# Activated and weighed expert dots: groups of 8 instead of 16 in three of four halves

### Which function is being tuned?

```python
        eidx = jnp.take_along_axis(cidx, fi, axis=-1)
        g = jax.nn.softmax(fv, axis=-1)
        act = jax.nn.gelu(jnp.einsum('thkd,td->thk', u[eidx], xb).astype(jnp.float32), approximate=False)
        return jnp.einsum('thk,thkd->td', (g * act).astype(xb.dtype), v[eidx])
```

### Which lines change?

`GROUP` is handed to `Experts` for the first three halves; the last half uses `GROUP_LAST`, which is unchanged. In the three halves Gelu and the multiplication by the gates act on 8 columns at a time instead of 16. The group's size also enters `need` (how far U must be ahead of a step of V) and `ready` (the earliest step at which ACT may build a diagonal).

```diff
 UR, VR, DR = 5, 4, 4
 UR2, VR2 = 1, 14
-GROUP = 16
+GROUP = 8
 GROUP_LAST = 8
```

### Where does the old version spend its time?

The page is one execution under the profiler, slowest core; times in us unless marked ns, Lnnn a source line. Parts: engine busy times, 40 slices in busy tenths (PEclk is TensorE's granted clock), DMA queues, the critical chain, the costliest instruction groups (busy, mean ns, idle before and its releaser), DMA issues. The chain is left out here.

```text
span 5600.6 us, 50189 instructions
## 1 busy us (share of the span) xinstructions
PE 4332.7 (77%) x15868; PEld 2654.2 (47%) x15868; DVE 3537.3 (63%) x7830; ACT 1211.6 (22%) x3035; POOL 2473.7 (44%) x2215
## 2 busy tenths in 40 slices
PE   7955876568677999589687777978678798767777
PEld 6334765543333665263344566554344476323333
DVE  4055638866678546686676857966677754855544
ACT  2042311121332112120432311121142201111111
POOL 0000010166555544546565322455555553477776
PEclk9975987689788999799798888988889899878889
DMA  4311631389787887789889955688878798799999
GB/s 141 118 60 39 242 122 51 124 291 356 255 278 268 313 297 271 272 303 382 287 300 326 342 191 196 209 288 321 309 268 276 268 359 278 245 365 409 409 409 365
DMA packets 579390, 1484.67 MB, mean 265 GB/s; under 512 B 60104, under 2 KB 251176, under 8 KB 572616
## 3 DMA queue, kind: packets, MB, share of 16 engines
q0 software_dynamic: 307200, 1115.82, 55.2%
q1 hardware_dynamic: 258968, 331.39, 17.8%
q10 hardware_dynamic: 12960, 34.26, 1.6%
HBM read 1435.37 MB, written 45.93 MB: 264 GB/s over the span
## 5 line engine op out<-in xcount | busy, mean ns | idle before, releaser
L2720 PE MATMUL duo<-vring,diag 128*128 128x512 f32 (+1 forms) x2976 | 1529.5, 664 | 397.5 <-DMA vring<-in_peer_v,eidx 175.0
L2592 POOL DMA_INDIRECT uring<-in_peer_u,eidx x981 | 1136.3, 1158 | 1111.3 <-DVE uring L2628 660.8
L2673 POOL DMA_INDIRECT vring<-in_peer_v,eidx x1024 | 1129.5, 1103 | 1077.9 <-PE duo L2720 475.5
L2720 PEld LDWEIGHTS duo<-vring,diag 128*128 128x128 f32 (+1 forms) x2976 | 597.0, 210 | 1207.3 <-issue 972.7
L2628 DVE SCALAR_TENSOR_TENSOR uring<-uring,xr 128x1024 f32<-128x1024 f32 x795 | 959.2, 1220 | 214.6 <-DMA uring<-in_peer_u,eidx 188.7
L688 PE MATMUL duo<-wx,xT 128*128 128x512 f32 (+3 forms) x1440 | 606.0, 579 | 33.6 <-PEq L132 33.6
L2753 DVE SCALAR_TENSOR_TENSOR x_tok<-vring,wt,x_tok 128x1024 f32<-128x1024 f32 x296 | 384.8, 1300 | 103.3 <-DMA vring<-in_peer_v,eidx 77.8
L2701 ACT ACTIVATE diag<-ident,wt 128x128 f32<-128x128 f32 x728 | 269.9, 395 | 734.2 <-PE duo L2720 656.0
L688 PEld LDWEIGHTS duo<-wx,xT 128*128 128x128 f32 (+1 forms) x1440 | 240.0, 178 | 386.8 <-issue 384.7
L2628 DVE SCALAR_TENSOR_TENSOR uring<-uring,duo 128x1024 f32<-128x1024 f32 x201 | 245.2, 1221 | 268.9 <-DMA uring<-in_peer_u,eidx 266.7
L532 PE MATMUL duo<-xT,wx 128*128 128x264 f32 (+1 forms) x1536 | 361.2, 400 | 37.3 <-ACT newcols L555 30.8
(11 more groups left out here) (472 smaller groups left out, 5287.5 us busy)
## 6 DMA issues: line engine op xcount, KB each, us to landing
wx<-in_w_in SPq DMA_DIRECT2D x32, 2048.0 KB
wx<-in_w_in SPq DMA_DIRECT2D x48, 1024.0 KB, 8.0
wm<-in_w_in SPq DMA_DIRECT2D x32, 1024.0 KB, 10.8
wm<-in_w_branch_a SPq DMA_DIRECT2D x32, 1024.0 KB, 9.8
wq<-in_peer_wq SPq DMA_DIRECT2D x32, 1024.0 KB, 7.5
tokm<-tout ACTq DMA_DIRECT2D x64, 256.0 KB
eb<-decays SPq DMA_DIRECT2D x32, 512.0 KB, 5.2
s_h<-in_state_ssm SPq DMA_DIRECT2D x16, 1024.0 KB, 7.6
```

The source lines that it names most:

```text
L2592: pool.indirect_dma_start(out=E.rings.urows[K % E.ur], out_offset=None, in_=table, in_offset=bass.IndirectOffsetOnAxis(ap=E.tiles[q][3][:, ...
L2673: pool.indirect_dma_start(out=E.rings.vrows[K % E.vr], out_offset=None, in_=table, in_offset=bass.IndirectOffsetOnAxis(ap=E.tiles[q][3][:, ...
L2720: mm = pe.matmul(G.bank[6 + c][0:m, :], G.diag[:, R % DR, 0:m], E.rings.vrows[K % E.vr][:, c * BANK:(c + 1) * BANK], start=first, stop=las ...
```

### What were the times without the change?

| | before |
|---|---|
| time, median of 3 runs | 5605.58 us (5603.68 to 5607.71) |
| the profiled execution's own time, its span | 5602.27 us, 5600.6 us |
| mean granted TensorE clock | 0.867 |
| busy: PE, DVE, POOL, ACT | 4332.7, 3537.3, 2473.7, 1211.6 us |
| indirect gathers, queue q0 | 1115.82 MB, 55.2% of 16 engines' span |

### What was expected?

The prediction took gathers (DMA) and TensorE as alternating limits in the first three halves, with ScalarE far from full. It summed 5605.6 + 8 + 4 + 8 to about 5626 us, took 5622 because the terms overlap, range 5600 to 5655.

### Faster or slower?

The edit hardly moved the run time (+0.3%).

| | before | after |
|---|---|---|
| time, median of 20 runs each | 5603.77 us (5582.9 to 5612.71) | 5617.61 us (5608.21 to 5629.68) |
| ratio | | 1.003, 95% interval 1.0022 to 1.0039 |
| the profiled execution's own time, its span | 5602.27, 5600.6 us | 5606.07, 5604.4 us |
| busy: PE, DVE, POOL, ACT | 4332.7, 3537.3, 2473.7, 1211.6 us | 4308.9, 3536.2, 2473.2, 1287.2 us |
| mean granted TensorE clock | 0.867 | 0.870 |

The change costs 13.8 us by the medians. The profiled execution of after is shorter than all of its 20 timed runs and only 3.8 us longer than that of before, so the two spans can't be subtracted to find the 14 us. The traces are read here for single waits, and timed runs decide.

What follows compares the result with a forecast made beforehand.

Steps and rivals of the forecast that it cites:

- Slower by about 0.3%: Whole kernel: 5622 us forecast from a base of 5605.6; slower by over 0.2% was given chance 0.57.
- Table loads and small Gelus: ScalarE, first three halves: 48 more Gelus (10 us) and some 60 us of table loads, mostly slack; 8 us counted.
- ScalarE held at Gelu until the last dot: First three halves: twice as many waits for a group's last dot, some holding up evictions TensorE needs; 4 us.
- Diagonals: First three halves: each group's first diagonal can't be built ahead; 50 us at most, a tenth to a third shows; 8 us.
- The way to no loss: First three halves: added work and diagonal waits vanish, shorter chunks smooth gathers; 5600 us; within 0.2% had chance 0.30.

### Why was the prediction right in the time and wrong in most of its sum?

**Slower by about 0.3%: right.** 5622 us was forecast and 5617.61 measured, 13.8 us over before. The main cause is where the diagonals stand in ScalarE's list. A diagonal is the small matrix that ScalarE builds and TensorE multiplies with a gathered expert row. With groups of 16 or 8 the first slot of a group is built only in its own step and the second one step ahead, all others two. Groups of 8 have twice as many such slots, and at four places one of them falls behind the opening work of another stage: TensorE waited 7.1, 4.2, 8.1 and 4.1 us there, 23.5 us in all, where before it waited 0.6, 0, 0.6 and 0. With the change made but the diagonals left at their old places, the kernel took 5610.35 us against 5610.16 of before (ratio 1.0, 0.9991 to 1.001).

That the forecast came so close was in part luck. It was added up as 8 us for table loads and small Gelus, 4 us for ScalarE held at Gelu and 8 us for diagonals. The first two, 12 us, were not found, and the third was too small.

**Table loads and small Gelus, 8 us: failed.** Their number was forecast well (some 48 loads more, 53 came; ScalarE's busy time rose by 75.6 us). But no such cost was measured: the kernel with all of them and the old places is within 0.1% of before, by its interval 5.6 us at most for this and the next term together. The step took a part of ScalarE's new work as exposed with no row that showed anyone waiting for it. The Trainium skill ("ScalarE: Activation LUTs", What ACT_TABLE_LOAD costs) gives 1283 ns for a load plus about 1380 ns of draining for each switch. The trace has the load at 1.283 us, and Gelu started 1.29 us after the load did (1530.23 to 1531.52), so the further 1.38 us is not seen at that place.

**ScalarE held at Gelu until the last dot, 4 us: not found.** ScalarE's waits for the last dot of a group grew from 468.1 to 730.9 us. In the kernel with the old places they are 730.7 us, and it is as fast as before. They were slack and stayed slack; a cost of a few us is not excluded.

**Diagonals, 8 us: right in its idea, wrong in its reading, its shape and its size.** The prediction read 16 waits of 1.05 us from 1400 to 2300 us, took them for one at each group of a half, and expected 48 more like them, of which a tenth to a third shows. That the numbers agree was a coincidence: by the program's plan only 4 of the 16 waits stood at the first slot of a group and 2 at a second; from 1050 to 5000 us it was 10 first slots in 47 waits. Only 24 diagonals changed their place in ScalarE's list, 11 first and 13 second slots of a group, and four of these 24 made the four new waits of 4 to 8 us. In the view that the prediction read (TensorE's weight loads) 47 waits of 59.6 us became 55 of 94.0; in that of the matmuls 12 of 13.4 us became 16 of 35.6. Such a slot costs next to nothing where ScalarE is ahead. Behind a border of two stages it costs 4 to 8 us, since the diagonal then stands behind what the next stage does first on ScalarE: 9.9 us in the SSD stage at 1522 us, 3.0 of them a wait for VectorE, and 3.1 us of squares in the norm at 2086 us.

Put alone on the kernel before, with groups of 16 for Gelu, the places of groups of 8 gave 8.1 us by the medians, ratio 1.0012 (1.0000 to 1.0024). The whole change gave 1.003 (1.0022 to 1.0039); whether it really costs more is barely told by these intervals. The traces have a reason for it: where Gelu and its table load stand ahead of the late diagonal the waits are 7.1 and 8.1 us, without them 5.6 and 5.3. So ScalarE's added work does count, but only ahead of such a diagonal.

**What of the 23.5 us reaches the end.** In the two SSD stages (the state-space part of the mixer) the delay shows in what follows. From the first matmul of the stage to the first that uses the decay matrices it took 24.9 and 25.1 us before, and 28.0 and 29.4 after: 3.2 + 4.4 = 7.6 us. With the places alone changed it took 26.7 and 26.6 us, with Gelu alone changed 24.8 and 23.9. The rest of the two waits, 15.2 us together, is taken up by waits for VectorE that stood there before: in this stretch they shrank from 10.9 to 6.3 us and from 10.1 to 7.7. At the two waits of 4 us the stage's own transposes had waited 4.3 us for ScalarE anyway. The first of them came 6.3 us after ScalarE's first square before and 7.0 and 7.2 us after it in the change, so 0.8 and 0.9 us show. That places about 9 of the 14 us. Where the others arise is open. The spans of single executions, which scatter by 20 to 30 us, can't say. A part may come through TensorE's clock: over the timed runs its mean granted value was 0.8685 in the kernel before, 0.8682 with Gelu alone changed and 0.8670 with the places alone changed. Among runs of the kernel before, 0.001 less went with some 2 us more, so by an estimate from these numbers 3 of the 8.1 us of the places go along with the clock. Whether the lower clock is a cause or follows from the waits no run shows.

**The way to no loss, that everything vanishes behind gathers and matmuls:** true for the added work as far as could be measured, false for the late diagonals. The Trainium skill ("Perfetto Trace Analysis", Sequencer Loop) has an engine instruction wait in its queue for its semaphore; the trace agrees, with the cumulative sums at 1535.65 us behind the waiting expert matmul, 13.9 us into the stage instead of 6.9.

**At groups of 4** the time was 1.005 times before (1.0035 to 1.0066), 33.6 us by the medians. The places of groups of 4 alone gave 1.0027 (1.0013 to 1.0041), 19.4 us, and the added Gelus and table loads alone 1.0013 (0.9998 to 1.0027), 12.2 us: there a small cost of the tables is possible and not shown.

### What carries over to other kernels?

When a constant sets the size of a group, look for everything else it feeds. Here it set how far ahead an engine may work, and that cost the time, while its visible price, some 76 us more of busy time on an engine with slack, cost nothing measurable by itself. Interleaved lists are paid for at the borders of stages: find the few instructions that moved across one, and ask what stands ahead of them in the list of the engine that builds their operand. Before multiplying the mean of some waits by a number of groups, look where each of them stands: 16 waits beside 16 groups proved to be 4 group starts. When a total of waits grows, split it by stretches.

### What did the runs show of the hardware that was not expected?

Nothing new of the engines. That 53 more table loads of 1.283 us each on ScalarE, at 23% busy, leave the time within 0.1% was not expected. Two kernels whose TensorE, GpSimd and SyncE lists are equal still scatter by 0.4 to 0.5% from run to run (5582.9 to 5612.71 and 5608.21 to 5629.68 us), so a single trace could not have found 14 us.
